# Three places of a hybrid-layer kernel: a norm weight awaited later, conv state turned by VectorE, a reordered prologue

**Profile.** How to read it: one execution, slowest core, us unless ns; L and a number is a source line. 1 busy time by engine, 2 the same in 40 slices (tenths; PEclk the granted TensorE clock), 3 DMA queues, 4 the chain that set the end, 5 groups by cost and what they waited for, 6 DMA issues and landing times.

```text
span 1619.6 us, 27981 instructions; the slowest of 8 cores (1600.4 to 1619.6 us)
## 1 busy us (share of the span) xinstructions
PE 1442.7 (89%) x8634; PEld 714.8 (44%) x8634; DVE 1013.6 (63%) x1880; ACT 789.0 (49%) x1795; POOL 511.8 (32%) x553
## 2 busy tenths in 40 slices
PE   1777989889889765999999999999999999999997
PEld 0444545444444432444444444444444444444453
DVE  4467675677787643765755755755755746756762
ACT  1456666667667542543543543533534534534521
POOL 1234233253353332332332332322322322322321
PEclk9989998899899777999999999999999999999999
DMA  9489353566843456942022022022031031022003
GB/s 271 164 184 194 74 105 71 107 136 118 164 94 57 76 83 126 176 94 52 1 53 52 1 57 49 1 65 40 1 72 33 1 79 27 0 56 36 9 15 53
DMA packets 38061, 123.40 MB, mean 76 GB/s; under 512 B 4795, under 2 KB 14233, under 8 KB 37578
## 3 DMA queue, kind: packets, MB, share of 16 engines
q0 software_dynamic: 21584, 53.84, 21.4%
q1 hardware_dynamic: 14720, 66.13, 15.3%
q10 hardware_dynamic: 1612, 1.63, 0.4%
HBM read 104.99 MB, written 54.24 MB: 98 GB/s over the span
## 4 chain that ended last, share of the span: by engine, by line
PE 45%; DVE 16%; issue 14%; ACT 12%; POOL 6%; DMA 4%; DVEq 1%; POOLq 1%; SPq 0%; ACTq 0%
PE ps L1566 19%; PE ps L1550 11%; DVE cc L1731 6%; ACT cc L1651 6%; POOL a_sb L1846 5%; PE ps L611 4%; PE ps L512 3%; DVE mx L986 3%; ACT cc L1658 2%; PE ps L561 2%; DMA y_prompt<-z 2%; DVE z L1055 1%; ACT z L834 1%; ACT xb L765 1%; DMA W_up<-w_in 1%
## 5 line engine op out<-in xcount | busy, mean ns | idle before, releaser
L1731 DVE SCALAR_TENSOR_TENSOR cc<-ps,cwb,cc 128x510 f32<-128x510 f32 x704 | 480.8, 744 | 198.2 <-ACT cc L1651 180.3
L1550 PE MATMUL ps<-xT,W_up 128*128 128x512 bf16 x2176 | 482.8, 380 | 31.8 <-DVE cc L1731 31.1
L1651 ACT ACTIVATE cc<-ps,cwb 128x510 f32<-128x510 f32 x352 | 257.3, 774 | 362.9 <-POOL a_sb L1846 245.6
L1846 POOL TENSOR_TENSOR a_sb<-cc,cc 128x510 bf16<-128x510 f32 x176 | 225.4, 1281 | 453.7 <-ACT cc L1658 427.5
L1550 PEld LDWEIGHTS ps<-xT,W_up 128*128 128x128 bf16 x2176 | 206.3, 98 | 302.8 <-issue 68.7
L1566 PE MATMUL ps<-W_dn,a_sb 128*128 128x512 bf16 (+1 forms) x1408 | 308.6, 379 | 0.0
L1566 PEld LDWEIGHTS ps<-W_dn,a_sb 128*128 128x128 bf16 (+1 forms) x1408 | 149.7, 107 | 146.5 <-issue 1.5
L1252 POOL TENSOR_TENSOR stat<-stat,mhalf 128x1 f32<-128x1 f32 (+1 forms) x103 | 69.0, 670 | 332.2 <-DVE stat L410 331.6
L795 ACT ACTIVATE P<-ps,nm 128x256 bf16<-128x256 f32 (+2 forms) x264 | 119.6, 463 | 97.4 <-DVE nm L988 67.3
L512 PE MATMUL ps<-xT,W_in 128*128 128x512 bf16 x576 | 149.4, 408 | 0.0
L1550 PE MATMUL ps<-xT,W_in 128*128 128x512 bf16 x640 | 141.8, 379 | 0.2 <-DVE cc L1731 0.2
(11 more groups left out here) (207 smaller groups left out, 1492.7 us busy)
## 6 DMA issues: line engine op xcount, KB each, us to landing
y_prompt<-z POOLq DMA_DIRECT2D x56, 512.0 KB, 5.3
x<-xp SPq DMA_DIRECT2D x32, 512.0 KB, 6.7
x_in<-y_prompt SPq DMA_DIRECT2D x28, 512.0 KB, 4.0
W_up<-w_up POOLq DMA_DIRECT2D x16, 384.0 KB, 6.0
W_dn<-w_down POOLq DMA_DIRECT2D x2, 2816.0 KB, 65.9
W_up<-w_in SPq DMA_DIRECT2D x8, 640.0 KB, 12.7
W_up<-w_o SPq DMA_DIRECT2D x8, 512.0 KB, 6.0
y_prompt<-z POOLq DMA_DIRECT2D x8, 504.0 KB, 5.6
```

The source lines that it names most:

```text
L1550: ins = pe.matmul(out=bank(t, bk), lhsT=up_weights(t, hv, j, c), rhs=t.x1nT[:, c, :], start=(c == 0), stop=(c == 7))
L1651: act.activation(out=t.cc[k % 2][hv][:, 0:WOUT], in_=bank(t, GV[k % 2][hv])[:, 2:512], func=AF.Identity, bias=t.cwb[:, ch, 3:4], scale=t.c ...
L1731: dve.scalar_tensor_tensor(out=c, in0=bank(t, GV[k % 2][hv])[:, i:i + WOUT], scalar=t.cwb[:, hv * NJ + j, i:i + 1], in1=c, op0=ALU.mult, o ...
L1846: pool.tensor_tensor(out=t.a_sb[:, j, 0:WOUT], in0=c[0][:, 0:WOUT], in1=c[1][:, 0:WOUT], op=ALU.mult).then_inc(s.a_mul, 1)
```

**Timings so far.**

| what | before |
|---|---|
| median of 3 runs | 1620.39 us (lowest 1617.71) |
| profiled execution, slowest core | 1620.89 us |
| its span | 1619.6 us (1600.4 to 1619.6 us over the cores) |
| PE / DVE / ACT / POOL busy | 1442.7 / 1013.6 / 789.0 / 511.8 us |
| DMA share from 20 to 40 us | 1.00 in both slices of 10 us (310 and 328 GB/s) |
| DMA share from 50 to 60 us | 0.01 |
| x block 4, issue to landing | 26.44 to 40.55 us |
| W_dn, second half | issued at 625.2 us, landed 73.7 us later; first read at 706.2 us |
| last up chunk of the FFN's first window ends | 705.9 us |

**Task.**

```python
h = rms_norm(x, g_pre_mix); z = h @ w_in + b_in        # 1024 -> q 512 | k 128 | v 128 | u 512
attn = sliding-window attention(q, k, v), 128 back, ALiBi, sinks
pool = trailing means over 2/4/8/16 positions, minus the token, linear map per group
x = x + rms_norm(concat(rms_norm(attn), rms_norm(pool)) @ w_o, g_post_mix)
up = rms_norm(x, g_pre_ffn) @ w_up                     # 1024 -> 2 * 2816
c = conv_b + sum_i up[t - 2 + i] * conv_w[i]           # width 3; a decode token reads state_conv (2 rows)
x = x + rms_norm((gelu(c[:2816]) * c[2816:]) @ w_down, g_post_ffn)
# also returned: new k, v, pool and conv states (conv: last two rows of up, for prompt and decode tokens)
```

**Change tried.** The wait for the second norm weight (`g_post_ffn`) moves from ahead of the FFN's first conv to ahead of its first tail. The decode tokens' conv state is loaded in pieces of 32 columns, with 32 rows by 32 columns per block, and turned by two VectorE transposes at up chunk 12 of the last window; the new state is turned by one VectorE transpose behind the small batch's conv and stored in pieces of 32 columns; all 88 TensorE transposes of both go. In the prologue, chunks 0 and 1 of W_in are issued first, the rest ahead of x blocks 2 to 4, and the broadcast constants behind x block 4 on SyncE's queue instead of at the start on ScalarE's; the bias table is loaded behind the first two norms' powers; block 0 is projected behind the transposes of x blocks 0 and 1, and VectorE takes the five norms and eight scalings in another order, with the wait for all constants between the norms of blocks 3 and 4.

```diff
...
             t.sc_sb2 = rows[:, 0:44 * 32].rearrange("p (c r) -> p c r", c=44)
-            t.sc_in = rows[:, 44 * 32:44 * 32 + 512]
+            t.sc_in = [rows[:, 44 * 32:64 * 32].rearrange("p (c r) -> p c r", c=20),
+                       t.g_pre_ffn_bc[:, 0:24 * 32].rearrange("p (c r) -> p c r", c=24)]
             free = t.x1nT[:].rearrange("p a b -> p (a b)")
-            t.up_m = free[:, 0:1584].bitcast(F32).rearrange("p (c n) -> p c n", c=44)
-            t.tap_m = free[:, 1584:2288].bitcast(F32).rearrange("p (j n) -> p j n", j=11)
-            t.a_m = free[:, 2304:3008].rearrange("p (j n) -> p j n", j=NJ)
-            t.tm_sb = t.a_sb[:].rearrange("p a b -> p (a b)").bitcast(F32)
+            t.up_m = free[:, 0:2816].bitcast(F32).rearrange("p (c n) -> p c n", c=44)
+            t.tap_m = free[:, 2816:3520].bitcast(F32).rearrange("p (j n) -> p j n", j=11)
+            t.a_m = t.xb2[:, 0:704].rearrange("p (j n) -> p j n", j=NJ)
+            t.tm_sb = early[:, 0:1408].rearrange("p (c n) -> p c n", c=44)
...
     pe.wait_ge(s.ident_ready, 1)
-    for a in range(5):
-        a_tr(a)
+    a_tr(0)
+    a_tr(1)
     pe.wait_ge(s.win, 16)
     pe.wait_ge(s.a_xT, 1)
...
     ins.then_inc(s.z_mm, 1)
+    for a in range(2, 5):
+        a_tr(a)
     for name in ("k", "q0", "q1", "q2", "q3"):
         project(1, name)
...
     act.dma_start(out=t.cw_in[0:44, 3, :], in_=d.conv_b.rearrange("o (c p) -> (o c) p", p=128)).then_inc(s.d_cw, 16)
...
-    act.dma_start(out=t.g_post_mix_bc[:], in_=d.g_post_mix.partition_broadcast(128)).then_inc(s.d_const, 16)
     for a in range(5):
         a_sq(a)
-    act.wait_ge(s.fm, 3)
+    act.wait_ge(s.fm, 2)
...
     dve.tensor_scalar(out=t.fmq[:], in0=t.fm[:, 0:4], scalar1=0.125, scalar2=None, op0=ALU.mult).then_inc(s.fm, 1)
-    for a in range(4):
...
-        a_evac(a)
-    a_mean(4)
+    a_mean(0)
...
+    a_evac(0)
+    scale_win(2)
+    scale_win(3)
+    a_mean(1)
+    scale_win(4)
+    a_scale(1)
+    scale_win(5)
+    a_evac(1)
+    scale_win(6)
+    scale_win(7)
+    a_mean(2)
+    dve.wait_ge(s.row_tr, 2)
+    dve.tensor_copy(out=t.cwb[:].rearrange("p c i -> p i c"), in_=bank(t, PTB)[:, 0:176].rearrange("p (i c) -> p i c", i=4)).then_inc(s.cw_sb, 1)
+    step(dve.tensor_reduce(out=t.meta_rows[:], in_=t.ident_f[:, 112:128], axis=AX.X, op=ALU.add))
+    a_scale(2)
+    a_evac(2)
+    a_mean(3)
     dve.wait_ge(s.d_const, 112)
     dve.tensor_scalar(out=t.nsink[:], in0=t.sink_bc[:], scalar1=-1.0, scalar2=None, op0=ALU.mult).then_inc(s.fm, 1)
-    dve.wait_ge(s.row_tr, 2)
...
+    a_scale(3)
+    dve.wait_ge(s.z_mm, 4)
+    dve.tensor_tensor(out=t.z0[:, 0:256], in0=bank(t, PTB)[:, 0:256], in1=t.b_kvu[:, 0:256], op=ALU.add).then_inc(s.z0, 1)
+    a_evac(3)
+    a_mean(4)
+    dve.wait_ge(s.z_mm, 5)
+    dve.tensor_tensor(out=t.z0[:, 256:768], in0=bank(t, 7), in1=t.b_kvu[:, 256:768], op=ALU.add).then_inc(s.z0, 1)
     a_scale(4)
     dve.tensor_tensor(out=t.W_pool[:].rearrange("p g e -> p (g e)"), in0=t.wp_in[:], in1=t.ps_bc[:], op=ALU.mult).then_inc(s.wpool, 1)
     step(dve.tensor_copy(out=t.b_k[:], in_=t.b_kvu[:, 0:128]))
     dve.wait_ge(s.wpool, 1)
...
     a_evac(4)
-    dve.wait_ge(s.z_mm, 4)
...
     dve.wait_ge(s.z0, 1)
     dve.tensor_scalar(out=t.v0[:], in0=t.z0[:, 128:256], scalar1=t.meta_rows[:], scalar2=None, op0=ALU.mult)
-    dve.wait_ge(s.z_mm, 5)
...
     dve.wait_ge(s.fm, 3)
...
-    pool.dma_start(out=t.B[:], in_=d.c_bias.rearrange("p (h k) -> p h k", h=8)).then_inc(s.d_bias, 16)
...
     pool.memset(t.P[1][:], 0.0).then_inc(s.p_zero, 1)
     pool.wait_ge(s.mhalf, 1)
-    for a in range(5):
+    for a in range(2):
+        a_pow(a)
+    pool.dma_start(out=t.B[:], in_=d.c_bias.rearrange("p (h k) -> p h k", h=8)).then_inc(s.d_bias, 16)
+    for a in range(2, 5):
         a_pow(a)
...
+    load_win(0)
+    load_win(1)
...
     sp.wait_ge(s.x_zero, 1)
...
+    load_win(2)
+    load_win(3)
     load_x(1)
-    for c in range(4):
+    for c in range(4, 8):
         load_win(c)
-    load_x(2)
-    load_win(4)
-    load_win(5)
...
-    load_x(4)
+    for a in range(2, 5):
+        load_x(a)
+    sp.dma_start(out=t.b_kvu[:], in_=d.b_in[:, 512:1280].partition_broadcast(128)).then_inc(s.d_const, 16)
+    sp.dma_start(out=t.sink_bc[:], in_=d.sinks.partition_broadcast(128)).then_inc(s.d_const, 16)
+    sp.dma_start(out=t.cinv[:], in_=d.c_cinv.rearrange("o (g t) -> o g t", g=4).partition_broadcast(128)).then_inc(s.d_const, 16)
+    sp.dma_start(out=t.wp_in[:].rearrange("p (g e) -> p g e", g=4), in_=d.w_pool.rearrange("(g c) e -> c g e", c=128)).then_inc(s.d_const, 16)
+    sp.dma_start(out=t.ps_bc[:], in_=d.pool_scale.partition_broadcast(128)).then_inc(s.d_const, 16)
+    sp.dma_start(out=t.b_v[:], in_=d.b_in[:, 640:768].partition_broadcast(128)).then_inc(s.d_const, 16)
+    sp.dma_start(out=t.g_post_mix_bc[:], in_=d.g_post_mix.partition_broadcast(128)).then_inc(s.d_const, 16)
     load_x(5)
...
     for w in range(NWIN):
         if w == LAST:
-            for q in range(11):
-                pe.wait_ge(s.d_sc, 16 * (q + 1))
-                before = claim(TR2[q % 2], s.sc_sb, q + 1)
-                pe.wait_ge(before[0], before[1])
-                for i in range(4):
-                    ins = pe.transpose(out=bank(t, TR2[q % 2])[:, i * 32:(i + 1) * 32],
-                                       in_=t.sc_in[0:32, i * 128:(i + 1) * 128], identity=t.ident_f[0:32, 0:32])
-                ins.then_inc(s.sc_tr, 1)
-                up(w, 2 * q)
-                up(w, 2 * q + 1)
+            for j in range(NJ):
+                up(w, j)
             mini_up()
         else:
...
                 pe.wait_ge(s.n_xT, MINI - 3)
-    for q in range(11):
-        before = claim(TR2[q % 2], s.tm_sb, q + 1)
...
-        ins.then_inc(s.tm_tr, 1)
     mini_down()
...
                     act.copy(out=t.up_m[:, hv * NJ + 11 * m:hv * NJ + 11 * m + 11, :],
-                             in_=mini_bank(t, m, hv)[:, :, 16:MCOLS]).then_inc(s.m_up, 1)
+                             in_=mini_bank(t, m, hv)[:, :, 2:MCOLS]).then_inc(s.m_up, 1)
...
-    dve.wait_ge(s.d_gffn, 16)
     for w in range(NWIN):
         for j in range(NJ):
-            if w == LAST and j % 2 == 0:
-                q = j // 2
-                dve.wait_ge(s.sc_tr, q + 1)
-                dve.tensor_copy(out=t.sc_sb2[:, q * 4:(q + 1) * 4, :],
-                                in_=bank(t, TR2[q % 2])[:, 0:128].rearrange("p (c r) -> p c r", c=4)).then_inc(s.sc_sb, 1)
+            if w == LAST and j == 12:
+                dve.wait_ge(s.d_sc, 128)
+                dve.transpose(out=t.sc_sb2[:, 0:20, :], in_=t.sc_in[0][:]).then_inc(s.sc_sb, 1)
+                dve.transpose(out=t.sc_sb2[:, 20:44, :], in_=t.sc_in[1][:]).then_inc(s.sc_sb, 1)
             conv(w, j)
             if j == 1 and w > 0:
                 tail(4 * w - 1)
             if j == 18 and w < LAST:
                 norm_scale(4 * w + 4)
         if w == LAST:
-            dve.wait_ge(s.sc_sb, 11)
+            dve.wait_ge(s.sc_sb, 2)
             for m in range(2):
                 for hv in range(2):
                     mini_conv(m, hv)
+            dve.transpose(out=t.tm_sb, in_=t.up_m).then_inc(s.tm_sb, 1)
         for i in range(4):
             if w < LAST:
                 norm_evac(4 * w + 4 + i)
...
                 norm_evac(MINI)
+            if w == 0 and i == 0:
+                dve.wait_ge(s.d_gffn, 16)
             if i < 3:
                 tail(4 * w + i)
-    for q in range(11):
-        dve.wait_ge(s.tm_tr, q + 1)
-        if q == 0:
-            dve.wait_ge(s.dn_mm, 2 * MINI)
-        dve.tensor_copy(out=t.tm_sb[0:18, q * 512:(q + 1) * 512], in_=bank(t, TR2[q % 2])[0:18, :]).then_inc(s.tm_sb, 1)
     tail(MINI - 1)
     tail(MINI)
...
                 load_norm(MINI)
             if w == LAST and i == 0:
                 sp.wait_ge(s.n_xb, MINI - 3)
-                for q in range(11):
-                    if q:
-                        sp.wait_ge(s.sc_tr, q)
-                    sp.dma_start(out=t.sc_in[0:32, :], in_=d.sconv[:, q * 512:(q + 1) * 512]).then_inc(s.d_sc, 16)
-    sp.wait_ge(s.tm_sb, 11)
-    sp.dma_start(out=d.conv_prompt, in_=t.tm_sb[0:2, :]).then_inc(s.out, 16)
-    sp.dma_start(out=d.conv_sample[:, 1, :], in_=t.tm_sb[2:18, :]).then_inc(s.out, 16)
+                rows = d.sconv.rearrange("r (j q e) -> q r j e", q=4, e=32)
+                for q in range(4):
+                    sp.dma_start(out=t.sc_in[0][q * 32:(q + 1) * 32], in_=rows[q][:, 0:20, :]).then_inc(s.d_sc, 16)
+                    sp.dma_start(out=t.sc_in[1][q * 32:(q + 1) * 32], in_=rows[q][:, 20:44, :]).then_inc(s.d_sc, 16)
+    sp.wait_ge(s.tm_sb, 1)
+    cp = d.conv_prompt.rearrange("r (j q e) -> q r j e", q=4, e=32)
+    cs = d.conv_sample[:, 1, :].rearrange("r (j q e) -> q r j e", q=4, e=32)
+    for q in range(4):
+        sp.dma_start(out=cp[q], in_=t.tm_sb[q * 32 + 14:q * 32 + 16]).then_inc(s.out, 16)
```

(45 more changed lines are left out.)

**Predicted.** The prediction took three places, each with its own limit, as serial pieces: end 8.2 + 3, FFN's start 7, prologue 7, together 25 us, from 1620 to 1595 us, with a range of 1584 to 1608 us.

**After the run.** New time over old: 0.9908, so faster.

The changed kernel took 1606.01 us in the median, against 1621.39 us for the kernel before in the same runs: a ratio of 0.9908, with a 95% interval of 0.9882 to 0.9935, 14.9 us less by the ratio. The forecast was 1595 us, so the time fell the forecast way, by 0.9% in place of 1.5%.

A forecast was written before the change was run, and what follows sets the result against it.

The forecast's parts named there:

- 8.2 us behind the last down block: End of the last window: without TensorE and VectorE alternating over turned state, the small batch's down follows directly, 8.2 us less.
- 3 us between the up chunks of the last window: Last window: eleven groups of incoming transposes go, 4.5 us less, with 1.5 us taken back for two VectorE transposes.
- the prologue's 7 us: Prologue: block 0's projection ahead of x block 4 frees 8.7 us, the constants' wait costs about 2 us; 7 us taken.
- The 8.7 us: Prologue: block 0's projection, formerly 44.7 to 53.4 us, goes ahead of x block 4's work, freeing 8.7 us.
- The term of 2 us: Prologue: same bytes must land before the wait for the constants, now ahead of two norms, costing about 2 us.
- The FFN's start: First conv no longer waits for the second norm weight: 8 us fall away, about 7 us remain after W_dn's landing.
- The feared way to slower: Last window: 128-byte pieces load slowly, up chunk 12 waits 60 us, time 1655 us; chance 0.03 of over 2% slower.
- the sum of 25 us: Whole kernel: 8.2 + 3 + 7 + 7 = 25 us less, from 1620 to 1595 us, 1.5%.
- the end: Last window: 8.2 us behind the last down block plus 3 us between up chunks.

**Why the prediction was right in its direction and too high in its sum.**

**The main cause of the gain is the conv state turned by VectorE.** With that part alone on the kernel before, the time was 1613.1 us, a ratio of 0.9939 (0.9917 to 0.9961), and the mean span of the eight cores fell by 10.6 us, where the whole change brought 14.4 us. The forecast for it was 8.2 us behind the last down block and 3 us between the up chunks of the last window; measured were 8.1 us and 1.9 us (2.4 us in the whole change). The eleven round trips between TensorE and VectorE behind the last down block count in full, because TensorE had nothing else between that block and the small batch's down. Of the incoming transposes, 11 times 0.43 us (4.7 us; the forecast put 4.5 us), about half is given back: from the window's first up chunk to its first down TensorE stands still for 2.0 us in the whole change and 2.4 us with this part alone, in place of 0.4 us. VectorE does the same turning in three instructions of 0.83, 0.93 and 1.64 us.

**The term that failed: the prologue's 7 us.** The forecast was that block 0's projection, done ahead of the last loads, frees 8.7 us, and that the wait for the constants, now ahead of two norms, costs about 2 us. With the new prologue alone on the kernel before, the time stayed: a ratio of 0.999 (0.9974 to 1.0005), and 0.6 us less in the mean core span. The 8.7 us were right: with the wait moved behind the norm of the last block, the first 512 tokens' projection started at 46.4 us in place of 54.6 us, 8.3 us earlier. The term of 2 us was far too small, and one term was missing.
- The constants had gone from ScalarE's queue, where their loads were issued from the third microsecond on, to the end of SyncE's queue. There the last one was issued at 32.2 us on the slowest core and landed 20.0 us later. In the mean of the cores it landed at 46.6 us in place of 34.1 us. In the kernel before VectorE came to the wait at 43.4 us and did not stand still; in the changed kernel it stood still for 7.4 us in the mean (2.95 to 12.94 us), with the norms of two blocks behind it. So the projection started 1.3 us earlier (2.6 us with the prologue alone), not 7. The forecast went by bytes ("the same bytes still have to land"); the place in the queue was not in it. A page agrees in part: the Trainium skill, "DMA: Bandwidth & Descriptors", section "Issuing engines are not separate DMA queues", has loads from several engines interleave on the same 16 DMA engines. In the kernel before the same load, issued from ScalarE at 8.9 us beside W_in's chunks, took 23.7 us to land, so a second queue gave the constants an early place, not a fast path.
- TensorE, done with block 0, then had nothing to do. The granted clock fell from 1.00 to 0.50 (slowest core), and the first 40 matmuls of the projection took 10.9 us in place of 8.8 us: 2.1 us that the forecast did not have. They cancel what the earlier start gave.

That the wait is to blame was shown by moving it: with only the block-0 bias awaited there, and the other six constants behind the norm of block 4, the projection started at 46.4 us and the mean core span fell by another 5.9 us, to 1592.3 us (1602.1 us for the slowest core). Loading the constants earlier instead was not tried.

**The FFN's start: right mechanism, the size off.** The forecast was 8 us gone and 1 us given back to W_dn's landing. In the mean of the cores the stretch from the first tap to the first conv was 6.0 us long and became 0.9 us; the 8.9 us were those of the slowest core's profile, the longest of the eight. The first down came 1.8 us (that part alone) to 2.6 us (the whole change) later behind the first conv. In the whole change TensorE stood still for W_dn on six of eight cores, by up to 3.55 us and 1.9 us in the mean, a wait that no core had in the kernel before. By the traces that leaves 3.3 us for this part alone and 2.5 us within the whole change; by the mean core span this part alone is worth 3.7 us. That an earlier W_dn would bring the rest was not tried.

**The feared way to slower did not occur.** The loads of the conv state in pieces of 128 bytes landed 3.6 to 3.7 us after their issue in the median, and VectorE read them some 46 us after the last was issued. The Trainium skill, "DMA: Bandwidth & Descriptors", section "Specifications", puts the smallest transfer for full rate at 512 bytes; no run here shows what these pieces lose by that, since they had landed long before anything waited for them.

So the sum of 25 us shrank to 14.4 us: 10.6 of the 11.2 forecast for the end, 3.7 of 7 for the FFN's start, 0.6 of 7 for the prologue (14.9 us by the three parts alone). The time of 1606 us lies inside the stated 1584 to 1608 us, close to its upper end: the width of the range took up a term of 7 us that came to nothing.

**What to carry to other kernels.**

When work is moved ahead of a wait, look at what the wait now stands in front of and which transfer ends it: one semaphore for seven loads waits for the last of them, even if the next instruction needs only one. Give the load that is needed first a semaphore of its own (5.9 us here); putting the loads of a shared queue in the order of first use is the obvious companion, which no run here tried. A wait's length read from the slowest core can be the longest of all (8.9 us here, 6.0 us in the mean); take it from all cores, and ask which load or engine stands next in line once it is gone.

**What was not expected of the hardware.**

The granted clock of a TensorE that waits in the prologue goes from 1.00 to 0.50, and moving the start of the work by 7 us did not avoid it: the first 40 matmuls took 10.8 to 10.9 us in the mean of the cores in all three kernels with the new prologue. They took 8.8 us in the old one, where block 0's projection ran right up to them and had itself begun slowly, as its first two groups of 32 equal matmuls show (kernel before, core 7):

```profile
44.71 3.62 PE L689 MATMUL ps<-PT,W_in 128*128 128x128 bf16 x32
48.12 2.44 PE L695 MATMUL ps<-PT,W_in 128*128 128x128 bf16 x32
```

So the late small projection had served as a warm-up. In the changed kernel it begins as slowly at 29.1 us (3.57 us, then 2.55 us, core 2), and the large projection begins slowly once more. The profile's granted clock reads 1.00 from 25 to 45 us in the kernel before, where eight transposes take 1.01 us, and also where eight take 0.61 us, so there the durations tell more than the clock column.

VectorE turns 128x1408 values of 32 bits, in blocks of 32 by 32, in 1.64 us, about 1.2 ns for each column of 128, where TensorE and VectorE together took 8.2 us for the same state in eleven groups of four transposes.

One load of 512 KB took 20.0 us from issue to landing behind other loads of its queue, while the DMA share was 0.35 from 35 to 40 us and 0.94 from 45 to 50 us. With the DMA engines idle for part of that time, bytes alone do not explain the 20 us; the cause stays open.
